# Key norms as rows: one product and a spread by DMA in a two-block transformer kernel

## Chip, core and metric

The kernel runs on one core of a Trainium2 chip. The metric is the device time of one launch in microseconds, the median of three runs. TensorE (PE) multiplies, VectorE (DVE), ScalarE (ACT) and GpSimd (POOL) work on vectors, and SyncE (SP) issues most of the DMAs.

## What is computed

A sequence of 512 tokens of width 1024 goes through two blocks of two layers each. In the first block a layer is a mixer, a cross attention over 256 memory tokens, and a gated FFN with a short convolution. The mixer of its second layer is a dilated attention with 8 heads of 128; the cross attention has 4 heads of 256. The change touches these two, in both layers for the cross attention:

```
def _rms(x, g):
    xf = x.astype(jnp.float32)
    y = xf * lax.rsqrt(jnp.mean(xf * xf, axis=-1, keepdims=True) + EPS)
    return (y * g.astype(jnp.float32)).astype(x.dtype)

def _odd_mixer(h, w_in, q_norm_g, k_norm_g, rel_bias, w_out):
    q, k, v = _split_cols(h @ w_in, (OD_OUT, OD_OUT, OD_OUT))
    q = _rms(_split_heads(q, DSA_HEADS), q_norm_g)
    k = _rms(_split_heads(k, DSA_HEADS), k_norm_g)
    o = _dilated_attention(q, k, _split_heads(v, DSA_HEADS), rel_bias)
    return _merge_heads(o).astype(h.dtype) @ w_out

def _memory_cross_attention(h, mem_h, w_q, w_kv, q_norm_g, k_norm_g, w_o):
    q = _rms(_split_heads(h @ w_q, XA_HEADS), q_norm_g)
    mk, mv = _split_cols(mem_h @ w_kv, (XA_HEADS * XA_HD, XA_HEADS * XA_HD))
    mk = _rms(_split_heads(mk, XA_HEADS), k_norm_g)
    ...
```

The norm of a key is one factor for each head and token. The second block (another attention, convolution and pooling) is not touched.

## The kernel before

Activations lie feature-major: 128 features on the partitions, tokens along the free axis. Weights come as units of 1 MB (128 x 2048 f32), which SP loads into two buffers `raw`. ScalarE rounds each unit into `wH`, VectorE subtracts (`wL = raw - wH`, line 1688), and TensorE multiplies three times for each tile (high x high, high x low, low x high; line 460). A job is 256 output columns, written to one half of the PSUM tile `G`; `job_done` tells the readers, `job_free` TensorE that the half is free, `wl_ready` that a unit is split. A unit is split when the job two before the one that uses it is done. The order is written out by hand for each engine, and each engine works in order. The counted helper `step` of ScalarE and VectorE waits for a job, reads it, and splits a unit.

Squares for norms: ScalarE squares a job's output into `sq`, and TensorE sums the square over the partitions by products with a single column of ones (`stats`). The result has tokens on the partitions, one column for each head and group of 128 tokens. VectorE makes the mean (`rstd`, `rstd_raw`, into `ms`), and GpSimd takes it to the power -1/2 into `rsb` (keys) or `rsq` (queries), line 2703. A query factor is used like that, as a scalar of a partition. A key factor has to vary along the free axis: `columns` on VectorE (line 1817) copies the columns of one head from `rsb` into `wide`, and `spread` on TensorE (line 552) transposes each column, broadcast to 128 x 128, so that every partition of `psT` gets the row. VectorE then multiplies the keys with `psT` (line 2275 in the mixer, 2371 in the cross attention).

Mixer of the second layer: jobs 0 to 3 are keys, 4 to 7 queries, 8 and later values. After the squares' products of jobs 5 to 8 TensorE does two heads (two spreads of four transposes). The attention follows; its first score waits for `kv_ready`.

Cross attention: jobs 0 to 3 are keys, 4 to 6 values, over 256 memory tokens, so each is half as long as another job; then come four query jobs. Beside jobs 1 to 4 the norm tiles of x are made, two for each job: VectorE scales (`norm`, line 1834), ScalarE rounds (line 1284), GpSimd subtracts (line 2711). After job 6 the key norms are finished, and after each query job TensorE makes one spread of two transposes. GpSimd's program at this place is `norm()`, then the key norms, then those of the queries:

```
norm(m_h[l], m_l[l], M)
norm()
rstd(rsb, 8)
for j in range(4):
    rstd(rsq, ST, ST * j)
```

Of the kernel before, what the change touches and what calls it, by code (L numbers as in the profile page):

```python
# [15 lines left out]
F32 = mybir.dt.float32  # L16
F32R = mybir.dt.float32r
I32 = mybir.dt.int32
ALU = mybir.AluOpType
# [192 lines left out]
def program(nc, a, out, scratch):  # L212
    ctx = contextlib.ExitStack()
    with ctx:
# [56 lines left out]


# [6 lines left out]
        KX, MV, XQ, XP, XPT = 12, 16, 20, 28, 32  # L279

# [3 lines left out]
        OQ, OK, OV, OE, OP, OPT = 0, 8, 16, 24, 32, 36  # L284

# [73 lines left out]
        b33_in, b33_mask = sem("b33_in"), sem("b33_mask")  # L359
        bias_sub, bias_exp, bias_sum, bias_ln, bias_row, bias_out = (  # L360
# [79 lines left out]
        def _(pe):  # L440
# [101 lines left out]
            def spread(w=S, o=None, pair=False):  # L542
# [11 lines left out]
                c.bc.off += 1  # L554

# [159 lines left out]
            for l in range(2):  # L715
# [164 lines left out]
                else:  # L880
                    for j in range(9):
# [8 lines left out]
                        if 5 <= j <= 8:  # L890

                            spread()
                            spread()
# [98 lines left out]
                for j in range(7):  # L992
# [9 lines left out]
                    if 1 <= j <= 4:  # L1002
                        stats("pair", j - 1, ntt=2, added=7 * l + j)
                keys_read = c.stat.v
                for j in range(4):
                    plain(h_op, operand=normed if j == 0 else None)
                    spread(w=M)
# [237 lines left out]
        def _(act):  # L1245
# [109 lines left out]

            def ffn(l, gain, final=False):
# [81 lines left out]
            for l in range(2):  # L1438
# [52 lines left out]
                else:  # L1491
# [5 lines left out]
                    for j in range(9):  # L1497
                        step(square if j < 8 else None)
                    probs = lambda r: ws[:, OP + r % 4, 0:(r % ST + 1) * P]
# [39 lines left out]
                for j in range(7):  # L1539
                    step((lambda g: square(g[:, :, 0:M], M)) if j < 4 else None)  # L1540
                    if 1 <= j <= 4:
                        heads(h_tiles[2 * j - 2:2 * j])
                for j in range(4):
# [136 lines left out]
        def _(dve):  # L1680
# [133 lines left out]
            def columns(first, n=ST):  # L1814
# [3 lines left out]
                c.bc.off += 1  # L1818

# [234 lines left out]
            for l in range(2):  # L2054
# [201 lines left out]
                else:  # L2256
                    rstd(4, ST, D)
                    by_token(1)
                    for j in range(9):
                        if j < 4:  # L2260
                            step(squared(j, store(ws[:, OK + 2 * j:OK + 2 * j + 2, :])))
                        elif j < 8:
                            if j == 4:
                                rstd_raw(4, rsb, 1, P)
                                first = c.bc.off
                                columns(0)
                                columns(4)
# [3 lines left out]
                        if 5 <= j <= 8:  # L2271

                            dve.wait_ge(rb_ready, c.bc.v)
                            for h in (2 * j - 10, 2 * j - 9):
                                ins = V.tensor_tensor(ws[:, OK + h, :], ws[:, OK + h, :], psT[:, (first + h) % 2, :], ALU.mult)
                            if j < 8:
                                for h in (2 * j - 8, 2 * j - 7):
                                    columns(4 * h)
                            else:
# [70 lines left out]
                for j in range(7):  # L2350
                    if j < 4:
                        step(squared(j, store(kx[:, 2 * j:2 * j + 2, :], lambda g: g[:, :, 0:M])))
                    else:
                        step(values(j - 4))
                    if j < 4:
                        add_pair(j, M)
                    if 1 <= j <= 4:
                        norm(lambda k: x[:, k, :], lambda k: col1(l, "xa", k), tiles=range(2 * j - 2, 2 * j))
                rstd(4, 8, 256)
# [514 lines left out]
```

## Time and profile before

| what | value |
|---|---|
| median of 3 runs | 3120.78 us (3120.57 to 3122.59) |
| span of the profiled execution, first to last instruction | 3119.4 us |
| PE busy | 99% |
| DVE, ACT, POOL busy | 50%, 34%, 8% |
| mean granted clock of TensorE | 0.997 |
| HBM read | 291 MB, 95 GB/s over the span |

The page gives no other duration of the profiled execution than its span, which is 1.4 us below the median. Matmuls are pipelined, and the busy time of one reaches into the next, so TensorE's rows are read by their start times. `[idle ... <-X]` at the end of a row is the time that the engine sat idle ahead of it, and what released it.

### The profile page before, as it was taken

How to read it: one execution, taken by the hardware profiler on the slowest of the kernel's cores; microseconds unless marked ns; L12 is line 12 of the kernel's file. 1: busy time of each engine (PE TensorE's matmuls, PEld its weight loads, DVE VectorE, ACT ScalarE, POOL GpSimd, SP SyncE). 2: the span in 40 equal slices, each digit the busy share in tenths (PEclk: the TensorE clock that was granted, in tenths of full speed). 3: DMA queues.
4: the chain of work that ended last, by engine and by line, in shares of the span. 5: the costliest groups of instructions: out<-in, count | busy, mean ns of one | idle time of the engine just before them, and what ended most of it. 6: DMA issues, size and time to landing. Idle time of an engine off the chain costs nothing.

```text
span 3119.4 us, 37101 instructions
## 1 busy us (share of the span) xinstructions
PE 3097.3 (99%) x15540; PEld 2594.3 (83%) x15540; DVE 1563.7 (50%) x1889; ACT 1063.2 (34%) x1155; POOL 237.6 (8%) x139
## 2 busy tenths in 40 slices
PE   9999999999999999999999999999999999999999
PEld 7798988888889798888888778888888878888887
DVE  7564555554335554555435764544433766444432
ACT  3223343443223433444323332333323332333321
POOL 0002100010000020010000000111000000100100
PEclk9999999999999999999999999999999999999999
DMA  4412412223321131222233122222232322222222
GB/s 170 115 55 73 144 55 90 99 94 108 120 97 68 48 142 55 85 99 99 95 108 116 58 92 101 90 99 93 103 108 89 95 82 95 95 95 96 94 106 95
DMA packets 47567, 297.72 MB, mean 95 GB/s; under 512 B 7075, under 2 KB 7331, under 8 KB 13396
## 3 DMA queue, kind: packets, MB, share of 16 engines
q1 hardware_dynamic: 42336, 285.91, 25.9%
q10 hardware_dynamic: 5108, 10.02, 1.4%
q8 instruction: 96, 1.57, 0.2%
q14 instruction: 27, 0.22, 0.0%
HBM read 291.16 MB, written 4.75 MB: 95 GB/s over the span
## 4 chain that ended last, share of the span: by engine, by line
PE 91%; DVE 5%; ACT 2%; issue 1%; DMA 0%; ACTq 0%; POOL 0%; DVEq 0%; SPq 0%
PE G L460 83%; DVE wL L1688 1%; ACT wH L1255 1%; PE psS L816 1%; DVE mxt L1920 1%; PE psS L520 1%; PE psS L1017 1%; PE psS L1134 0%; PE G L1143 0%; PE G L1024 0%; PE psT L552 0%; DVE ws L2477 0%; PE psT L1170 0%; PE G L1058 0%; PE psS L949 0%
## 5 line engine op out<-in xcount | busy, mean ns | idle before, releaser
L460 PE MATMUL G<-hH,wH 128*128 128x512 f32 x2560 | 1015.4, 397 | 9.1 <-DVE wL L1688 3.9
L460 PE MATMUL G<-hH,wL 128*128 128x512 f32 x2560 | 998.8, 390 | 0.0
L460 PE MATMUL G<-hL,wH 128*128 128x512 f32 x2560 | 997.7, 390 | 0.0
L1688 DVE TENSOR_TENSOR wL<-raw,wH 128x2048 fp32r<-128x2048 f32 x260 | 626.5, 2410 | 634.3 <-ACT wH L1255 634.0
L460 PE MATMUL G<-wsr,wH 128*128 128x512 f32 (+1 forms) x2512 | 745.9, 380 | 0.4
L1255 ACT ACTIVATE wH<-raw 128x2048 fp32r<-128x2048 f32 x263 | 501.7, 1908 | 591.7 <-PE G L460 573.1
L460 PEld LDWEIGHTS G<-hH,wH 128*128 128x128 f32 x2560 | 481.5, 188 | 124.1 <-issue 20.3
L460 PEld LDWEIGHTS G<-hH,wL 128*128 128x128 f32 x2560 | 481.0, 188 | 102.3
L460 PEld LDWEIGHTS G<-hL,wH 128*128 128x128 f32 x2560 | 481.9, 188 | 97.9 <-issue 1.2
L460 PEld LDWEIGHTS G<-wsr,wH 128*128 128x128 f32 x2512 | 464.3, 189 | 91.0 <-issue 1.5
L460 PE MATMUL G<-wsr,wL 128*128 128x512 f32 (+1 forms) x1256 | 476.1, 379 | 0.0
L460 PEld LDWEIGHTS G<-wsr,wL 128*128 128x128 f32 x1256 | 236.9, 189 | 44.5
L2725 POOL TENSOR_TENSOR wsr<-sq,wsr 128x1024 f32 x44 | 105.9, 2406 | 841.0 <-ACT wsr L1377 841.0
L1377 ACT ACTIVATE wsr<-sq 128x1024 f32 x44 | 46.7, 1061 | 231.7 <-DVE sq L1943 231.7
L2703 POOL TENSOR_TENSOR rsb<-ms,neghalf 128x4 f32<-128x4 f32 (+4 forms) x21 | 37.5, 1788 | 1116.7 <-DVE ms L1742 956.0
L1346 ACT ACTIVATE ws<-ws,mxt 128x128 f32<-128x128 f32 (+3 forms) x96 | 54.0, 563 | 193.9 <-DVE mxt L1920 193.3
L1863 DVE TENSOR_TENSOR x<-x,G 128x1024 f32<-128x1024 f32 x38 | 46.4, 1221 | 146.0 <-PE G L460 146.0
L460 PE MATMUL G<-wH,hH 128*128 128x256 f32 x384 | 112.1, 292 | 0.0
L460 PE MATMUL G<-wL,hH 128*128 128x256 f32 x384 | 108.6, 283 | 0.0
L460 PE MATMUL G<-wH,hL 128*128 128x256 f32 x384 | 108.5, 283 | 0.0
L1811 DVE TENSOR_TENSOR sq<-G,hmask 128x1024 f32<-128x1024 f32 x44 | 53.8, 1222 | 90.6 <-PE G L460 90.3
L1811 DVE TENSOR_TENSOR tn<-G,hmask 128x1024 f32<-128x1024 f32 x44 | 53.9, 1225 | 86.3 <-PE G L460 85.9
(291 smaller groups left out, 2510.3 us busy)
## 6 DMA issues: line engine op xcount, KB each, us to landing
raw<-in_units SPq DMA_DIRECT2D x263, 1024.0 KB, 4.8
ws<-bias_rows SPq DMA_DIRECT2D x2, 1536.0 KB, 14.7
bias_rows<-ws ACTq DMA_DIRECT2D x1, 2560.0 KB
x<-in_x SPq DMA_DIRECT2D x4, 512.0 KB, 7.5
ws<-in_mem ACTq DMA_DIRECT2D x2, 1024.0 KB, 4.7
ws<-bias_rows ACTq DMA_DIRECT2D x1, 2048.0 KB, 8.2
out_x<-x SPq DMA_DIRECT2D x3, 512.0 KB, 7.1
ws<-in_decay ACTq DMA_DIRECT2D x1, 1280.0 KB, 7.6
```

What stands on the lines that cost most here:

```text
L460: mm = pe.matmul(o, mv if swap else wt, wt if swap else mv, start=first and n == 0, stop=last and n == 2)
L520: mm = pe.matmul(st[:, col:col + 1], lhs, ones[:, 0:1], start=True, stop=True)
L816: mm = pe.matmul(psS[:, n % 2, o:o + w], k_[:, ks:ks + P], q, start=True, stop=True)
L1017: mm = pe.matmul(psS[:, r % 2, 0:M], ws[:, XQ + 2 * h + t, qt * P:qt * P + P], kx[:, 2 * h + t, :], start=(t == 0), stop=(t == 1))
L1255: activation(wH[:, g.p, :], raw[:, g.p, :], ACT.Copy).then_inc(wh_ready, 1)
L1346: return activation(p_, p_, ACT.Exp, bias=mxt[:, r % 4:r % 4 + 1], accum_out=den[:, r % 4:r % 4 + 1])
L1377: activation(aH[:, bass.ds(i * 2, 2), :], sq[:, 1], ACT.Copy).then_inc(ffn_h, 1)
L1688: V.tensor_tensor(wL[:, g.p, :], raw[:, g.p, :], wH[:, g.p, :].bitcast(F32), ALU.subtract)\
L1811: V.tensor_tensor(dst, g, rb_pair, ALU.mult).then_inc(job_free, 1)
L1863: V.tensor_tensor(x[:, 2 * jj:2 * jj + 2, :], x[:, 2 * jj:2 * jj + 2, :], g, ALU.add)\
L2703: W.tensor_tensor(dst[:, at:at + cols], ms[:, at:at + cols], neghalf[:].to_broadcast([P, cols]), ALU.pow)\
L2725: W.tensor_tensor(aL[:, bass.ds(i * 2, 2), :], sq[:, 1], aH[:, bass.ds(i * 2, 2), :].bitcast(F32), ALU.subtract).then_inc(ffn_ready, 1)
```

## The change

The key norms are turned into rows by one product. VectorE marks that `rsb` is complete (`key_columns`, semaphore `kcols_ready`); TensorE multiplies `rsb` (its columns as weights) with the identity, which gives 32 rows of 128 in the mixer (8 heads x 4 groups) and 8 rows in a cross attention; VectorE copies them from `psT` to `rows`, a part of `wide`. ScalarE writes them to a DRAM tensor, waits for that, and reads them back to all 128 partitions (2 MB into `ws` tiles 36 to 43 in the mixer, 0.5 MB into tiles 32 and 33 in the cross attention). VectorE multiplies the keys with these tiles. The spreads and column copies of the keys go. In the mixer the multiplies move to jobs 7 and 8 and take two heads each. In the cross attention VectorE finishes the key norms ahead of its step of job 5, and TensorE does its product behind job 5.

```
@@ TensorE @@
+            def key_rows(n, nth):
+
+                pe.wait_ge(kcols_ready, nth)
+                pe.matmul(psT[0:n, 0, 0:P], rsb[:, 0:n], ident[:], start=True, stop=True).then_inc(krows_done, 1)
...
@@ TensorE, mixer @@
-                        if 5 <= j <= 8:
-
-                            spread()
-                            spread()
+                        if j == 5:
+                            key_rows(32, 2)
@@ TensorE, cross attention @@
                     if 1 <= j <= 4:
                         stats("pair", j - 1, ntt=2, added=7 * l + j)
+                    if j == 5:
+                        key_rows(8, 1 + 2 * l)
                 keys_read = c.stat.v
                 for j in range(4):
                     plain(h_op, operand=normed if j == 0 else None)
-                    spread(w=M)
...
@@ ScalarE @@
+            def key_norms(n, nth, at):
+
+                act.wait_ge(krows_ready, nth)
+                act.dma_start(rows_out[0:n, :], rows[0:n, :]).then_inc(krows_out, 16)
+                act.wait_ge(krows_out, 16 * nth)
+                act.dma_start(flat(at, n // 4), rows_out[0:n, :].rearrange("n p -> (n p)").unsqueeze(0)
+                              .to_broadcast([P, n * P])).then_inc(kn_in, 16)
...
@@ ScalarE: mixer, then cross attention, behind step j @@
+                        if j == 5:
+                            key_norms(32, 2, OKN)
...
+                    if j == 5:
+                        key_norms(8, 1 + 2 * l, KN)
...
@@ VectorE @@
+            def key_columns():
+
+                V.memset(tick[:, 0:1], 0.0).then_inc(kcols_ready, 1)
+
+            def key_rows(n, nth):
+
+                dve.wait_ge(krows_done, nth)
+                V.tensor_copy(rows[0:n, :], psT[0:n, 0, 0:P]).then_inc(krows_ready, 1)
...
@@ VectorE, mixer @@
                             if j == 4:
                                 rstd_raw(4, rsb, 1, P)
-                                first = c.bc.off
-                                columns(0)
-                                columns(4)
+                                key_columns()
...
-                        if 5 <= j <= 8:
-
-                            dve.wait_ge(rb_ready, c.bc.v)
-                            for h in (2 * j - 10, 2 * j - 9):
-                                ins = V.tensor_tensor(ws[:, OK + h, :], ws[:, OK + h, :], psT[:, (first + h) % 2, :], ALU.mult)
...
+                        if j == 5:
+                            key_rows(32, 2)
+                        elif j >= 7:
+                            dve.wait_ge(kn_in, 32)
+                            for h in range(4 * j - 28, 4 * j - 24, 2):
+                                ins = V.tensor_tensor(ws[:, OK + h:OK + h + 2, :], ws[:, OK + h:OK + h + 2, :],
+                                                      ws[:, OKN + h:OKN + h + 2, :], ALU.mult)
@@ VectorE, cross attention @@
                 for j in range(7):
+                    if j == 5:
+                        rstd(4, 8, 256)
+                        key_columns()
                     if j < 4:
                         step(squared(j, store(kx[:, 2 * j:2 * j + 2, :], lambda g: g[:, :, 0:M])))
                     else:
                         step(values(j - 4))
+                    if j == 5:
+                        key_rows(8, 1 + 2 * l)
...
-                rstd(4, 8, 256)
-                first = c.bc.off
-                columns(0, 2)
...
                 for j in range(3):
-                    columns(2 * j + 2, 2)
                     step(queries(j))
                     add_pair(j, S)
-                    dve.wait_ge(rb_ready, c.bc.v - 1)
+                    dve.wait_ge(kn_in, 16 + 32 * l)
                     ins = key_scale(j)
```

TensorE at the end of job 5 of the first layer's cross attention, before (line 460 is the job's product; `wsr` holds the memory's norm tiles here):

```order
1515 L460 MATMUL G<-wH,wsr 128x256 x2
1516 L460 MATMUL G<-wL,wsr 128x256
1517 L460 MATMUL G<-wH,wsr 128x256 [waits job_free,wl_ready]
1518 L460 MATMUL G<-wH,wsr 128x256
1519 L460 MATMUL G<-wL,wsr 128x256
```

and of the changed kernel:

```order
1515 L467 MATMUL G<-wH,wsr 128x256 x2
1516 L467 MATMUL G<-wL,wsr 128x256
1517 L566 MATMUL psT<-ident,rsb 8x128 [waits kcols_ready]
1518 L467 MATMUL G<-wH,wsr 128x256 [waits job_free,wl_ready]
1519 L467 MATMUL G<-wH,wsr 128x256
```

The 8-weight product and its wait stand between job 5 and job 6.

VectorE at the same place, from the norm tiles beside job 4 on, before (`ws<-G` is the read of a job, 1742 the mean of the key norms, 1817 the columns):

```order
278 L1834 SCALAR_TENSOR_TENSOR tn<-x,par,psT 128x512 [waits nl_ready,rb_ready]
279 L1834 SCALAR_TENSOR_TENSOR tn<-x,par,psT 128x512 [waits nl_ready]
280 L1724 COPY ws<-G 128x2x256 [waits job_done]
281 L1688 TENSOR_TENSOR wL<-raw,wH 128x2048 [waits wh_ready]
282 L1724 COPY ws<-G 128x2x256 [waits job_done]
283 L1688 TENSOR_TENSOR wL<-raw,wH 128x2048 [waits wh_ready]
284 L1742 TENSOR_SCALAR ms<-psS 128x8 [waits sq_used]
285 L1817 COPY wide<-rsb 128x2 [waits rb_ready,rs_ready]
286 L1817 COPY wide<-rsb 128x2 [waits rb_ready]
```

and of the changed kernel:

```order
278 L1866 SCALAR_TENSOR_TENSOR tn<-x,par,psT 128x512 [waits nl_ready,rb_ready]
279 L1866 SCALAR_TENSOR_TENSOR tn<-x,par,psT 128x512 [waits nl_ready]
280 L1765 TENSOR_SCALAR ms<-psS 128x8 [waits sq_used]
281 L1845 MEMSET tick 128x1 [waits rs_ready]
282 L1747 COPY ws<-G 128x2x256 [waits job_done]
283 L1711 TENSOR_TENSOR wL<-raw,wH 128x2048 [waits wh_ready]
284 L1850 COPY wide<-psT 8x128 [waits krows_done]
285 L1747 COPY ws<-G 128x2x256 [waits job_done]
286 L1711 TENSOR_TENSOR wL<-raw,wH 128x2048 [waits wh_ready]
```

The mean and the mark (which waits for GpSimd's `rs_ready`) have moved from behind step 6 to between the norm tiles and the read of job 5.

ScalarE there, of the changed kernel (1295 rounds norm tiles, 1266 a unit); before, only the two rows of DMA are missing:

```order
95 L1295 ACTIVATE hH<-tn 128x512 [waits tn_ready] x2
96 L1266 ACTIVATE wH<-raw 128x2048 [waits job_done,raw_in1]
97 L1370 DMA norm_rows<-wide 8x128 [waits krows_ready]
98 L1372 DMA ws<-norm_rows 128x1024 [waits krows_out]
99 L1266 ACTIVATE wH<-raw 128x2048 [waits job_done,raw_in0]
```

The rounding of the unit behind job 6 now stands behind two waits.

## Rows read from the trace of the kernel before

**Rows 1.** The page's part 1: busy us, share of the span, instructions.

```profile
PE 3097.3 (99%) x15540; PEld 2594.3 (83%) x15540; DVE 1563.7 (50%) x1889; ACT 1063.2 (34%) x1155; POOL 237.6 (8%) x139
```

**Rows 2.** Timeline (start us, us, engine, line), PE: first of job 6, of query job 0.

```profile
1142.33 0.40 PE L460 MATMUL G<-wH,wsr 128*128 128x256 f32 x2
...
1148.24 0.50 PE L460 MATMUL G<-hH,wH 128*128 128x512 f32 x1
```

**Rows 3.** Timeline, VectorE, second layer's cross attention: step 5.

```profile
1143.30 0.68 DVE L1724 COPY ws<-G 128x512 f32<-128x512 f32 x1
1145.89 2.29 DVE L1688 TENSOR_TENSOR wL<-raw,wH 128x2048 fp32r<-128x2048 f32 x1 [1.91 <-ACT wH L1255]
```

**Rows 4.** Timeline, PE: a round of spreads in the mixer and in the cross attention.

```profile
924.74 1.07 PE L552 MATMUL psT<-ident,wide 128*128 128x128 f32 x8
925.57 0.47 PE L460 MATMUL G<-hH,wH 128*128 128x512 f32 x1
...
1170.37 0.38 PE L552 MATMUL psT<-ident,wide 128*128 128x128 f32 x2
1170.59 0.39 PE L516 MATMUL psS<-ones,sq 128*128 128x1 f32 x3
```

**Rows 5.** Timeline, ScalarE in the mixer: squares of jobs 4, 5 and 6.

```profile
910.51 1.02 ACT L1271 ACTIVATE sq<-G 128x1024 f32<-128x1024 f32 x1 [9.90 <-PE G L460]
...
923.24 1.02 ACT L1271 ACTIVATE sq<-G 128x1024 f32<-128x1024 f32 x1 [9.90 <-PE G L460]
...
936.77 1.02 ACT L1271 ACTIVATE sq<-G 128x1024 f32<-128x1024 f32 x1 [10.71 <-PE G L460]
```

**Rows 6.** Line 552 alone: duration ns min/median/max, first and last start.

```profile
L552 PE MATMUL psT<-ident,wide x136: 270/272/303, 25.9 to 2770.5; 128*128 128x128 f32 x136
```

**Rows 7.** Timeline, VectorE in the mixer: columns, key multiplies of job 8, first score.

```profile
918.35 0.24 DVE L1817 COPY wide<-rsb 128x4 f32<-128x4 f32 x2
...
968.66 1.28 DVE L2275 TENSOR_TENSOR ws<-ws,psT 128x512 f32<-128x512 f32 x2
...
978.78 0.35 DVE L2290 SCALAR_TENSOR_TENSOR ws<-psS,rsq,ws 128x128 f32<-128x128 f32 x1 [1.81 <-PE psS L949]
```

**Rows 8.** DMA issues: queue, count, KB each, median us to landing.

```profile
ws<-bias_rows SPq DMA_DIRECT2D x2, 1536.0 KB, 14.7
...
ws<-bias_rows ACTq DMA_DIRECT2D x1, 2048.0 KB, 8.2
...
ws<-in_pool_inv ACTq DMA_DIRECT2D x2, 512.0 KB, 3.5
...
fwr<-in_units ACTq DMA_DIRECT2D x2, 32.0 KB, 3.5
```

**Rows 9.** Timeline, VectorE: an operation of 1024 columns on SBUF alone.

```profile
1097.57 1.23 DVE L1753 TENSOR_TENSOR sq<-sq 128x1024 f32<-128x1024 f32 x1 [1.13 <-ACT sq L1271]
```

**Rows 10.** Timeline, GpSimd: norm tiles 6 and 7, then the power of the key norms.

```profile
1143.47 2.56 POOL L2711 TENSOR_TENSOR hL<-tn,hH 128x512 fp32r<-128x512 f32 x2 [3.56 <-ACT hH L1284]
1152.77 1.64 POOL L2703 TENSOR_TENSOR rsb<-ms,neghalf 128x8 f32<-128x8 f32 x1 [6.74 <-DVE ms L1742]
```

**Rows 11.** Timeline, GpSimd, first layer: norm tiles 6 and 7.

```profile
351.09 2.55 POOL L2711 TENSOR_TENSOR hL<-tn,hH 128x512 fp32r<-128x512 f32 x2 [3.57 <-ACT hH L1284]
```

**Rows 12.** Timeline, PE: two products with idle time ahead of them.

```profile
9.98 0.50 PE L460 MATMUL G<-hH,wH 128*128 128x512 f32 x1 [2.48 <-DVE wL L2030]
...
1044.87 0.49 PE L949 MATMUL psS<-ws 128*128 128x128 f32 x2 [0.87 <-DVE mxt L1920]
```

**Rows 13.** Stretches: us, busy PE, PEld, DVE, ACT, POOL; granted clock; DMA share; GB/s.

```profile
7.00:13.00 6.00, 3.52 (x18) 2.82 (x17) 4.81 (x7) 5.45 (x8) 0.00 (x0) 1.00 1.04 429
...
1045.00:1052.00 7.00, 6.17 (x27) 4.95 (x28) 5.39 (x15) 4.24 (x13) 0.00 (x0) 0.76 0.00 0
1066.00:1076.00 10.00, 10.00 (x41) 8.44 (x41) 2.53 (x3) 3.63 (x4) 0.69 (x1) 0.66 0.26 79
...
282.00:286.00 4.00, 4.00 (x16) 3.32 (x16) 1.10 (x1) 2.85 (x2) 0.00 (x0) 0.57 0.00 0
```

More of the change, by code:

```diff
@@ L270, in program @@
         st = psS[:, 0, 0:64]
+        rows = wide[0:32, 1, S - P:S]
+        rows_out = nc.dram_tensor("norm_rows", (32, P), F32, kind="Internal").ap()
         QR, KR, V0, RG, SD, GQ, KEY, CUM, GI, GG, DEC, RST = 0, 4, 8, 12, 16, 19, 23, 27, 31, 35, 39, 43
@@ L279, in program @@
         KX, MV, XQ, XP, XPT = 12, 16, 20, 28, 32
+        KN = 32
         MEMT, MH, ML = (4, 24), (0, 36), (8, 40)
@@ L284, in program @@
         OQ, OK, OV, OE, OP, OPT = 0, 8, 16, 24, 32, 36
+        OKN = 36
         FQ, FK, FV, FP, CDEC, FNC, FPT, CX, CB, CC, PX_, PINV, PL = 0, 4, 8, 12, 42, 16, 24, 32, 34, 36, 38, 40, 42
@@ L359, in program @@
         b33_in, b33_mask = sem("b33_in"), sem("b33_mask")
+        kcols_ready, krows_done, krows_ready = sem("kcols_ready"), sem("krows_done"), sem("krows_ready")
+        krows_out, kn_in = sem("krows_out"), sem("kn_in")
         bias_sub, bias_exp, bias_sum, bias_ln, bias_row, bias_out = (
@@ L2270, in _ @@
                             step(tokens(ov[:, :, (j - 8) * 256:(j - 8) * 256 + 256], 1))
-                        if 5 <= j <= 8:
-                            dve.wait_ge(rb_ready, c.bc.v)
-                            for h in (2 * j - 10, 2 * j - 9):
-                                ins = V.tensor_tensor(ws[:, OK + h, :], ws[:, OK + h, :], psT[:, (first + h) % 2, :], ALU.mult)
[L2276 to L2279, printed above, removed]
+                        if j == 5:
[5 more added lines that the diff above has]
+                                                      ws[:, OKN + h:OKN + h + 2, :], ALU.mult)
+                            if j == 8:
                                 ins.then_inc(keys_ready, 1)
@@ L2371, in key_scale @@
                     return V.tensor_tensor(kx[:, 2 * j:2 * j + 2, :], kx[:, 2 * j:2 * j + 2, :],
-                                           psT[:, (first + j) % 2, 0:M].unsqueeze(1).to_broadcast([P, 2, M]), ALU.mult)
+                                           flat(KN, 2)[:, j * M:j * M + M].unsqueeze(1).to_broadcast([P, 2, M]), ALU.mult)
                 def query_norm(j):
@@ L2403, in between @@
                     if s_ == 0:
-                        dve.wait_ge(rb_ready, c.bc.v)
                         key_scale(3).then_inc(last_ready, 1)
```

## The prediction

> **What bounds the kernel now.** I read the page first. TensorE is busy for 99% of the span, every other engine for half or less [rows 1], so a microsecond that TensorE gives up is a microsecond of the kernel, and a microsecond that it stands still is one too. Busy times of its products say little about their price, since they overlap; the price is the distance from one start to the next. So the second view is TensorE's timeline, which I read by starts. The third is the timeline of VectorE, GpSimd and ScalarE around the two places that the change touches, to see how far each of them is behind TensorE when its result is wanted. The last is the granted clock in short stretches, since the change may make TensorE pause.
>
> The mixer of the second layer has room: between two jobs (12.7 us) VectorE and ScalarE idle for most of the time. The key and value jobs of the cross attention have none: they take about 6 us each, one 1 MB unit has to be split for each, and the three other engines pass the norm tiles on to each other beside that. There VectorE runs behind TensorE. TensorE starts job 6 at 1142.33 and the first query job at 1148.24 [rows 2], while VectorE reads job 5 only at 1143.30 and ends the split for the first query job at 1148.18, which is 1145.89 + 2.29 [rows 3].
>
> **Removed products.** In the mixer four rounds of eight transposes go. One round lies between the starts 924.74 and 925.57, 0.83 us [rows 4]; the distance of two squares of ScalarE grows from 12.73 to 13.53 us where a round lies between them [rows 5], 0.80 us. I take 0.81: 4 x 0.81 = 3.2 us. In each cross attention four rounds of two go. One round lies between 1170.37 and 1170.59, 0.22 us [rows 4], so 2 x 4 x 0.22 = 1.8 us. All of this is on TensorE and therefore on the path: together -5.0 us. The busy mean of 272 ns for one [rows 6] would make it much more, and is taken up among the rivals.
>
> **Added products.** Three products of 128 columns with 32 or 8 weights. The nearest row is a transpose, 0.83 / 8 = 0.10 us; one that is alone costs up to its own 0.27 [rows 6]. I take 0.3 us for the three (0.1 to 0.8).
>
> **The mixer's chain.** The row product stands where the first round of spreads stood, at 924.7 [rows 4]; the norms it needs are scaled at 918.3, where the columns are made now [rows 7]. No wait there. VectorE copies the rows after the split of job 5, about 928.5. ScalarE waits for that, writes 16 KB, waits for the landing, and issues the 2 MB spread. It would next be wanted at 936.77 [rows 5], so it has 8 us; the 32 KB transfer on its queue lands in 3.5 us [rows 8]. The spread of 2 MB must be there when VectorE multiplies at job 7, about 955.5. The nearest transfer is the 2 MB read from scratch at 8.2 us; the slowest of its kind, 1.5 MB beside weight units, took 14.7 [rows 8]. From 932 that gives 940 to 952 (19.6 us for 2 MB at the slower rate). Hidden, at 3 us left in the worst case. The weight units behind it on the same DMA engines are wanted two jobs later, and are hidden too. The key multiplies become four of 1024 columns, two of them at job 8. A 1024-column one from SBUF lasts 1.23 [rows 9], so two take 2.3 to 2.5 us where two of 512 took 1.28 [rows 7]; that delays the query norms by 1.1 us, and TensorE reaches the first score 0.8 us sooner. Before, VectorE idled for 1.81 us ahead of the first score row [rows 7]. 1.1 + 0.8 = 1.9: cost 0.1 at most, taken as nothing. The multiplies of the cross attention read a copy in SBUF in place of PSUM and keep their size.
>
> **The cross attention's chain: the price.** Here the order of the two engines does not fit. TensorE has the row product between job 5 and job 6, and it waits for VectorE's mark. VectorE makes that mark after the reciprocal root of the key norms, which now stands at the head of its step 5, after the norm tiles of step 4. Those tiles end at 1143.30 [rows 3]: already 1 us after job 6 should have started. Then the mean goes to GpSimd, which works in order and has the low halves of tiles 6 and 7 ahead of it: they run from 1143.47 for 2.56 us, to 1146.03 [rows 10]. The power of 8 columns takes 1.64 us [rows 10], so it ends about 1147.7; with the mark and the product itself TensorE starts job 6 at about 1148.0 to 1148.1 in place of 1142.33. That is 5.7 us of standing still, bounds 5.4 (mark and product overlap fully) and 6.2 (0.3 us more for two handovers). The first layer shows the same picture 792.4 us earlier: GpSimd's tiles begin at 351.09 [rows 11]. So 2 x 5.7 = 11.4 us.
>
> What else is delayed behind this wait? VectorE's read of job 5 moves from 1143.30 to about 1147.8, its split for the first query job ends at about 1150.7, and TensorE wants it at 1142.33 + 5.7 + 5.9 = 1153.9: covered by the delay itself. ScalarE waits, behind its split of step 5, for VectorE's copy of the rows (1151), for the write (3.5 us), and is wanted again when job 6 ends, at 1153.9: about 1 us late, on a split that is needed a whole query job (11 us) later. The 0.5 MB spread lands by about 1161 (3.5 us for that size, and 8.2 for four times as much [rows 8]), ahead of the first key multiply at about 1171. Nothing there. The old wait of VectorE for the same power, at 1152.77 [rows 10], lay inside the first query job; it was hidden and gives nothing back.
>
> **The clock.** A pause can bring a second cost here, a stretch at 1.2 GHz in place of 2.4. After 0.87 us of idle time ahead of 1044.87 (and another such pause behind it) [rows 12] the mean granted clock of 1045 to 1052 is 0.76, that is 7 x 0.24 = 1.7 us lost; after stretches of one-column products once 4 x 0.43 = 1.7 and once 10 x 0.34 = 3.4 [rows 13]. So the lower level costs 1.7 us or twice that. Part of it may fall into the pause itself. I take 1.7 us for each of the two pauses of 5.7 us: 3.4 us, bounds 0 and 6.8. But the trace also has a pause of 2.48 us, ahead of 9.98 [rows 12], with a granted clock of 1.00 around it [rows 13]. The Trainium skill, page "TensorE: Matmul & The Clock Gate", section "HAM oscillation — how this bites in real kernels", says that a long enough gap puts the engine back to the half-rate state, and that the cost is paid again at each such gap. By that rule the sum keeps both 1.7; by the row of the early pause alone it would keep neither, and the change would cost 6.7 us.
>
> **The sum.** -5.0 + 0.3 + 11.4 + 3.4 = +10.1 us. The profiled execution has a span of 3119.4 us; the median of the three runs is 3120.8, so about 1.4 us lie outside of it or between executions. Span 3129.5, time 3130.9 us: +0.32%. With all bounds at one side it is 10.8 + 0 - 5.1 + 0.1 = +5.8 and 12.4 + 6.8 - 4.9 + 0.8 = +15.1.
>
> **Rivals.**
> - The clock holds through the pauses: 3120.8 + 6.7 = 3127.5. For it speaks the early pause of 2.48 us; against it the stretches at the lower level, one of which follows much shorter pauses.
> - The lower level lasts twice as long, as at 1066 to 1076, or ScalarE's two waits come late on top (a write that takes over 5 us and a spread near 15 us): +13.5 to +16, 3134 to 3137. For it: one stretch of the three shown lasted so long.
> - Not slower: the transposes cost more than their distance. If each of the 48 gave back its busy 0.27 us, the gain would be 13.0 us in place of 5.0, and the sum 10.1 - 8.0 = +2.1, or -1.3 with the clock holding: 3119.5 to 3123. It decides at a price of 0.31 us for each (10.1 / 48 above the 0.10 taken). Against it speaks the distance of ScalarE's squares, which shows 0.80 us for eight.
> - The product does not hold TensorE up, because the mark is there before 1142.33: 3120.8 - 4.7 = 3116.1. For this GpSimd would have to be through 5.4 us sooner, and VectorE to reach the mean before its own norm tiles. No row shows that.
>
> **How the numbers follow.** The forecast (pauses with one or part of one clock stretch, 3128 to 3134) gets 0.70, the clock holding 0.10, the longer case 0.11, the dear transposes 0.05, no pause 0.04. The range 3126 to 3136 leaves out the last two and half of the longer case, about 0.15. About 0.2% (6.2 us) is what a measurement of this kernel can tell from no change. The forecast and the longer case lie above 3127.0, the clock case on its edge; dear transposes and no pause mostly within. Slower 0.85, the same 0.12, faster 0.03.
>
> **What the profile after would show.** TensorE idle for 5 to 6 us ahead of its 8-weight product in both cross attentions, put down to VectorE's mark or GpSimd's power; job 6 starting within 0.3 us after the power's end; granted clock near 0.5 for some 3 us of the ten that follow. In the mixer, squares 12.7 us apart at jobs 5 to 7 and no wait ahead of the 32-weight product. VectorE without a wait for the spread of the rows. The prediction fails if GpSimd does the power ahead of the two tiles, if the clock behaves otherwise than at 1045, or if TensorE's idle time at the first score of the mixer's attention grows by over half a microsecond.

## The result and the profile after

| | median us | lowest to highest | executions |
|---|---|---|---|
| before | 3120.78 | 3118.72 to 3122.59 | 7 |
| changed | 3131.05 | 3129.77 to 3135.09 | 7 |

The ratio is 1.0036, with a 95% interval of 1.0026 to 1.0045: the changed kernel is 10.3 us slower. In a later comparison the same two kernels stood at 3132.96 and 3121.62 us, again 1.0036. The profiled execution of the changed kernel took 3133.16 us, with a span of 3131.2 us, so 2.0 us lie outside the span. Its lines have new numbers: the products of the jobs are at line 467 (before: 460), the row product is at 566, the mark `tick` at 1845, the copy of the rows at 1850, the write and the spread at 1370 and 1372.

First the share of TensorE and its waits. This is the page's part 1 of the changed kernel (to be held against [rows 1]):

```profile
PE 3098.7 (99%) x15498; PEld 2595.3 (83%) x15498; DVE 1562.4 (50%) x1875; ACT 1063.1 (34%) x1155; POOL 237.4 (8%) x139
```

There are 42 products fewer: 48 transposes are gone, and 6 are recorded for three row products, two for each. TensorE's busy time is no shorter. The view of waits of the changed kernel, TensorE alone (us in total, times, longest), has a new first line; the ones under it are much as before:

```profile
PE psT L566 <- DVE tick L1845: 10.5, 2, 5.3
PE G L467 <- DVE wL L1711: 3.3, 5, 1.2
PE psS L959 <- DVE mxt L1952: 2.8, 3, 1.4
```

That is the two pauses that the prediction spoke of, one for each cross attention. What stands around the second, in the timeline of TensorE of the changed kernel (the last product of job 5, the row product, job 6, the first query job):

```profile
1147.44 0.28 PE L467 MATMUL G<-wL,wsr 128*128 128x256 f32 x1
1152.98 0.59 PE L566 MATMUL psT<-ident,rsb 128*8 128x128 f32 x2 [5.26 <-DVE tick L1845]
1153.51 0.80 PE L467 MATMUL G<-wH,wsr 128*128 128x256 f32 x2
...
1161.12 0.40 PE L467 MATMUL G<-hH,wH 128*128 128x512 f32 x1
```

and the two engines that it waits for, VectorE and GpSimd, in the same kernel and stretch:

```profile
1148.55 0.16 DVE L1765 TENSOR_SCALAR ms<-psS 128x8 f32<-128x8 f32 x1
1152.85 0.69 DVE L1747 COPY ws<-G 128x512 f32<-128x512 f32 x1 [4.13 <-issue]
1152.87 0.06 DVE L1845 MEMSET tick<- 128x1 f32 x1
```

```profile
1148.72 2.49 POOL L2741 TENSOR_TENSOR hL<-tn,hH 128x512 fp32r<-128x512 f32 x2 [3.56 <-ACT hH L1295]
1151.18 1.63 POOL L2733 TENSOR_TENSOR rsb<-ms,neghalf 128x8 f32<-128x8 f32 x1
```

The chain is the forecast one. VectorE makes the mean right behind its norm tiles, at 1148.55; before, it read job 5 at that place, at 1143.30 [rows 3]. So this stretch lies 5.25 us later than before, and I compare times after that shift. GpSimd does the two tiles first, then the power, which ends at 1152.81. The mark follows at 1152.87 and releases TensorE. Job 6 starts at 1153.51; before it would have been 1142.33 + 5.25 = 1147.58 [rows 2], so it is 5.9 us late.

Then look at the length of job 6, from its start to that of the first query job: 1161.12 - 1153.51 = 7.61 us, where it took 5.91 before [rows 2]. Nothing waits in it. The first layer, timeline of TensorE of the changed kernel:

```profile
358.87 0.59 PE L566 MATMUL psT<-ident,rsb 128*8 128x128 f32 x2 [5.26 <-DVE tick L1845]
359.39 0.80 PE L467 MATMUL G<-wH,wsr 128*128 128x256 f32 x2
...
366.48 0.40 PE L467 MATMUL G<-hH,wH 128*128 128x512 f32 x1
```

Here it is 7.09 us. Stretches of 12 us around the two pauses (us; busy time of the five engines; granted clock; DMA share; GB/s):

```profile
352.00:364.00 12.00, 6.74 (x44) 6.11 (x43) 5.66 (x8) 3.06 (x3) 4.09 (x3) 0.86 0.32 117
1148.00:1160.00 12.00, 7.02 (x41) 6.59 (x42) 3.79 (x6) 3.06 (x3) 4.08 (x3) 0.72 0.51 176
```

The clock was at its upper level all through the same places of the kernel before. The means of 12 us make 12 x 0.14 = 1.7 us and 12 x 0.28 = 3.4 us of granted clock lost, more than the fall cost: in the second layer it began in the pause itself, where it costs nothing (first microsecond with less than the full clock):

```profile
1150.00:1151.00 1.00, 0.00 (x0) 0.00 (x0) 0.00 (x0) 1.00 (x1) 1.00 (x1) 0.86 1.04 442
```

It was back by 1158. In the first layer it fell only as TensorE took up work again. Over whole executions the mean granted clock was 0.995 for the changed kernel (12 executions, each 0.994 to 0.996) and 0.997 for the one before.

The mixer of the second layer: ScalarE's timeline of the changed kernel, jobs 5 to 7. The row product lies in the first distance.

```profile
932.85 1.02 ACT L1282 ACTIVATE sq<-G 128x1024 f32<-128x1024 f32 x1 [9.90 <-PE G L467]
...
938.22 0.34 ACTq L1370 DMA_DIRECT2D norm_rows<-wide  x1
942.79 0.33 ACTq L1372 DMA_DIRECT2D ws<-norm_rows  x1
945.97 1.02 ACT L1282 ACTIVATE sq<-G 128x1024 f32<-128x1024 f32 x1 [10.30 <-PE G L467]
...
958.70 1.02 ACT L1282 ACTIVATE sq<-G 128x1024 f32<-128x1024 f32 x1 [9.90 <-PE G L467]
```

945.97 - 932.85 = 13.12 us with the row product in it, 958.70 - 945.97 = 12.73 with nothing in it. Before, it was 13.53 with a round of transposes [rows 5]. So each round was worth 0.80 us, and the 32-weight product costs 0.39 without any wait. ScalarE waited 4.6 us for its own 16 KB write, had issued the spread by 943.1, and was not wanted before 945.97. The spreads in the view of DMA issues of the changed kernel (KB each, median us to landing):

```profile
ws<-norm_rows ACTq DMA_DIRECT2D x1, 2048.0 KB, 7.0
...
ws<-norm_rows ACTq DMA_DIRECT2D x2, 512.0 KB, 3.6
```

The one of 2 MB landed at about 949.8. Its reader comes at 963.76, and VectorE did not wait (timeline, VectorE, changed kernel, job 8 and the first score):

```profile
976.24 2.35 DVE L2307 TENSOR_TENSOR ws<-ws 128x1024 f32<-128x1024 f32 x2
...
984.44 0.19 DVE L1799 TENSOR_TENSOR rsq<-rsq,rbc 128x32 f32<-128x32 f32 x1 [5.53 <-POOL rsq L2733]
984.70 0.06 DVE L2314 MEMSET tick<- 128x1 f32 x1
984.75 0.88 DVE L2328 TENSOR_SCALAR ws<-G,rbc 128x256 f32<-128x256 f32 x2
```

One more wait came out of it, a small one. TensorE's timeline at the first two scores, changed kernel:

```profile
985.10 0.39 PE L959 MATMUL psS<-ws 128*128 128x128 f32 x2
985.77 0.35 PE L467 MATMUL G<-wH,hH 128*128 128x256 f32 x1 [0.28 <-DVE ws L2328]
...
988.71 0.60 PE L959 MATMUL psS<-ws 128*128 128x256 f32 x2
```

and in the kernel before, TensorE:

```profile
978.36 0.39 PE L949 MATMUL psS<-ws 128*128 128x128 f32 x2
978.50 0.36 PE L460 MATMUL G<-wH,hH 128*128 128x256 f32 x1
...
981.46 0.60 PE L949 MATMUL psS<-ws 128*128 128x256 f32 x2
```

VectorE's reading of the value half, in the kernel before:

```profile
976.09 0.88 DVE L2298 TENSOR_SCALAR ws<-G,rbc 128x256 f32<-128x256 f32 x2
```

From score to score it was 3.10 us and is 3.61. The product behind the first score writes a value half whose PSUM has to be read first, by line 2328, and that reading is now late: it cost 0.5 us.

### The profile page after: what moved, and what is told of

Same layout as the page of the kernel before. It is cut to its first block, busy times and chain, and to the rows that moved or that the text cites. A ratio compares the mean times of both kernels' runs of the same rounds, so it can differ in the third digit from the quotient of the medians.

```text
span 3131.2 us, 37006 instructions
## 1 busy us (share of the span) xinstructions
PE 3098.7 (99%) x15498; PEld 2595.3 (83%) x15498; DVE 1562.4 (50%) x1875; ACT 1063.1 (34%) x1155; POOL 237.4 (8%) x139
## 4 chain that ended last, share of the span: by engine, by line
PE 89%; DVE 6%; ACT 3%; issue 2%; POOL 0%; DMA 0%; ACTq 0%; DVEq 0%; SPq 0%
PE G L467 82%; ACT wH L1266 1%; DVE wL L1711 1%; DVE mxt L1952 1%; PE psS L828 1%; PE psS L527 1%; PE psS L1028 1%; PE psS L1145 0%; PE G L1154 0%; PE G L1035 0%; DVE ws L2507 0%; PE psT L1181 0%; PE G L1069 0%; ACT ws L1357 0%; DVE ws L2320 0%
```

## The experiments

The theory to be tested: the change gives back 5.0 us of transposes; it loses two pauses of 5.7 us because TensorE's order has the 8-weight product where its norms are not there yet; and it loses another 3.4 us to the clock that falls in the pauses. Rivals: the transposes were dearer than their distance (then the pauses would have to cost more than seen); the fall of the clock costs nothing beyond the pause; the wait can't be got rid of by order alone, since something else on VectorE or ScalarE is late next.

**The mixer's half alone.** The cross attention keeps its transposes:

```diff
-                    if j == 5:
-                        key_rows(8, 1 + 2 * l)
                 keys_read = c.stat.v
                 for j in range(4):
                     plain(h_op, operand=normed if j == 0 else None)
+                    spread(w=M)
```

> The mixer has the row product and the DMA, the cross attention keeps its spreads and columns. My theory (the mixer's part is hidden and pure gain): squares of jobs 4 to 5, 6, 7 and 8 are 13.1 and 12.7 us apart, no wait for the spread, 3.2 us removed and 0.4 added for the product as the profile of the changed kernel shows it: -2.8 us, about 3118. A rival by which the mixer's DMA or its later query norms cost something would show 3120 or more and a wait ahead of the first score over 0.5 us.

Measured: 3119.76 us against 3121.26, ratio 0.9995 (0.9986 to 1.0004). A gain of 1.5 us where 2.8 was expected, and the interval holds both that and nothing. The trace of this kernel has the wait of 0.28 us behind the first score too, as the changed kernel has, which takes 0.5 of the 2.8.

**The cross attention's half alone.** The mixer keeps its transposes:

```diff
                         if j == 5:
-                            key_rows(32, 2)
+                        if 5 <= j <= 8:
+                            spread()
+                            spread()
```

> The cross attention has the row product behind job 5, the mixer keeps its spreads. My theory (the whole loss is here): two pauses of TensorE of 5.3 us ahead of the 8-weight product, two stretches at the lower clock worth 1.7 us or twice that, 1.8 us of transposes removed: +12 to +15 us, about 3134. A rival (a good part of the loss comes from the mixer) would show under 3131.

Measured: 3135.11 against 3121.26, ratio 1.0045 (1.0031 to 1.0058): +13.9 us. The whole loss is in this half, with its two waits of 5.3 us at the row product. The falls of the clock were dearer here than in the changed kernel: from the row product to the first query job it took 8.66 and 7.86 us, and 6.16 is what the same stretch takes at the full clock (the second filled kernel, below), so they cost 2.5 + 1.7 = 4.2 us. With that the terms make -1.8 + 11.4 + 4.2 = +13.8. The two halves add up to +12.4 (13.9 - 1.5), the changed kernel measured 10.3 and, in the later comparison, 11.3; the intervals, of some 3 to 4 us each way, allow that.

**What a transpose costs.** The kernel before, with each transpose of the key norms done four times, so 144 more:

```diff
-                            spread()
-                            spread()
+                            spread(reps=4)
+                            spread(reps=4)
...
-                    spread(w=M)
+                    spread(w=M, reps=4)
```

> The kernel before, with each transpose of the key norms done four times (48 become 192; the result is unchanged). It prices a transpose by addition, at a size well above the noise. Distance of starts (0.10 us each): 144 x 0.104 = +15 us, 3136. Busy time (0.27 us each): +39 us, 3160. If a part of them hid behind other waits it would be under +10.

Measured: 3136.93 against 3120.89, ratio 1.0047 (1.0034 to 1.0061): 16.0 us, or 0.11 us each. ScalarE's squares in this kernel, with 32 transposes between them:

```profile
928.99 1.02 ACT L1272 ACTIVATE sq<-G 128x1024 f32<-128x1024 f32 x1 [9.90 <-PE G L460]
945.14 1.02 ACT L1272 ACTIVATE sq<-G 128x1024 f32<-128x1024 f32 x1 [13.33 <-PE G L460]
```

16.15 - 12.73 = 3.42 us for 32, 0.107 each. The busy mean of 272 ns [rows 6] overstates the price two and a half times. That refutes the rival of the dear transposes.

**The pause filled, first try.** 40 plain products of 128 columns, which nobody reads, ahead of the 8-weight product, so that TensorE works where it stood still:

```diff
                     if j == 5:
+                        for n in range(40):
+                            pe.matmul(psS[:, 1, 0:P], ident[:], ident[:], start=True, stop=True)
                         key_rows(8, 1 + 2 * l)
```

> The changed kernel, with 40 products of 128 columns (identity by identity, 0.10 us each, 4.2 us in all, into a free part of psS) ahead of the waiting product of each cross attention; they add nothing to the result. They fit into the pause of 5.3 us, which is set by VectorE's mark. Theory of the clock (a pause of 5.3 us brings on a stretch at 1.2 GHz that costs 1.7 to 3.4 us): job 6 starts at the same distance from job 5, the granted clock stays at 1.00 behind it, and the time falls by 2 to 5 us against the changed kernel, to 3127 or 3129. Rival (the clock falls for another reason, or the fall costs nothing): the same time as the changed kernel, 3131; if the products delay the mark or do not fit, above it.

Measured: 3134.86 against 3121.26, ratio 1.0043 (1.0029 to 1.0056), above the changed kernel, where 3127 to 3129 was expected. The products had been priced like transposes, at 0.10 us. TensorE's timeline of this kernel:

```profile
1146.40 9.10 PE L1016 MATMUL psS<-ident 128*128 128x128 f32 x80
1155.42 0.39 PE L566 MATMUL psT<-ident,rsb 128*8 128x128 f32 x2
```

The 40 are recorded as 80 and take 9.1 us, 0.23 each, so they ran far beyond the mark at 1151.72. As a test of the clock it is indirect: the row product starts 3.7 us behind the mark, where in the changed kernel it is 0.1, so TensorE lost some 3.5 us more in each layer, 7 in all; but the time is only 3.8 above the changed kernel's 3131.05, which was measured in another comparison. The granted clock was 1.00 in both stretches.

**The pause filled, second try.** 22 of the products in place of 40, 5.1 us, and the changed kernel itself beside it on the same chip:

```diff
-                        for n in range(40):
+                        for n in range(22):
```

> The changed kernel with 22 plain products of 128 columns put ahead of each 8-weight row product, on numbers that nobody reads. The earlier filled run showed that such a product takes 0.227 us, so that 40 of them (9.1 us) ran beyond the pause; 22 take 5.0 us and end inside the pause of 5.3 us. Nothing else moves. Theory (the two drops of the granted clock are a cost of the pauses: 1.7 us behind the first, 3.4 behind the second, about half of it inside the pause): granted clock 1.00 around 350 to 370 and 1148 to 1160, a rest of the wait of 0.2 to 0.4 us ahead of the row product, and 3 us less than the changed kernel on this chip, about 3128. Rival (the drops cost nothing that the pause did not already cost): the time of the changed kernel, 3131.

> The changed kernel itself, on the same chip as the filled run, so that the two are compared in the same rounds. All theories: 3131, 1.003 to 1.004 of the kernel before, two waits of 5.3 us ahead of the 8-weight row products.

Measured: filled 3128.76 (11 executions), changed 3132.96 (5), before 3121.62; the ratios to before are 1.0024 (1.0015 to 1.0033) and 1.0036 (1.0022 to 1.005). The medians lie 4.2 us apart, but the two intervals overlap; the traces tell more. Stretches of the filled kernel:

```profile
352.00:364.00 12.00, 11.64 (x100) 11.23 (x99) 5.42 (x8) 3.06 (x3) 4.11 (x3) 1.00 0.37 124
1148.00:1160.00 12.00, 11.64 (x94) 11.01 (x93) 4.05 (x7) 3.09 (x4) 4.11 (x3) 1.00 0.47 171
```

and its TensorE around the second row product:

```profile
1152.57 0.39 PE L566 MATMUL psT<-ident,rsb 128*8 128x128 f32 x2 [0.36 <-DVE tick L1847]
1152.89 0.50 PE L467 MATMUL G<-wH,wsr 128*128 128x256 f32 x2
...
1158.73 0.40 PE L467 MATMUL G<-hH,wH 128*128 128x512 f32 x1
```

The row product waits for the same mark as in the changed kernel. From its start to the first query job it is 1158.73 - 1152.57 = 6.16 us, and the same 6.16 in the first layer. In the changed kernel it was 1161.12 - 1152.98 = 8.14 and 366.48 - 358.87 = 7.61. So the pauses cost 1.98 + 1.45 = 3.4 us beyond their own length, through the clock; in the second trace of the changed kernel 1.91 + 1.32 = 3.2. The means of the spans are 3127.1 and 3130.0, 2.9 apart. The two profiled executions alone would not show it, with spans of 3128.9 and 3129.2: the kernel also falls to the lower level elsewhere, and not the same way in each execution. From 240 to 300 us and from 1020 to 1090 the mean granted clock was 0.89 and 0.95 in the filled one, 0.91 and 0.98 in the changed one, which is 3.3 us more lost in the filled one. The useless work fills the pause and does not shorten it, so the filled kernel is still 7.1 us slower than before.

**The product one job later.** The row product, VectorE's copy of the rows and ScalarE's two DMAs move from behind job 5 to behind job 6, three edits of the same form; VectorE's mean and mark stay ahead of its read of job 5:

```diff
-                    if j == 5:
+                    if j == 6:
                         key_rows(8, 1 + 2 * l)
```

> The changed kernel, with the row product, VectorE's copy of the rows and ScalarE's DMAs of the cross attention one job later, behind job 6. VectorE's mean and mark stay ahead of its step of job 5. It parts the two costs of the mark's late time: TensorE's own wait at the product, and VectorE's lateness with the split for the first query job. Theory: no wait at the product (mark at 1147.8 on the old time scale, job 6 ends at 1148.1), but TensorE waits 2.5 us for the split ahead of the first query job (ready at 1150.7): 3120.8 - 5.0 + 1.4 + 2 x 2.5 = 3122, with at most one short stretch at the lower clock. Rival (VectorE's lateness is harmless, only the wait of TensorE costs): 3117. Rival (the mark's wait is as long there): 3129 or more.

Measured: 3123.36 against 3121.26, ratio 1.0005 (0.9996 to 1.0014). The wait at the row product is gone, the clock is 1.00, and what is late next is seen in VectorE's timeline of this kernel:

```profile
1146.15 0.69 DVE L1747 COPY ws<-G 128x512 f32<-128x512 f32 x1 [4.20 <-issue]
1146.17 0.06 DVE L1845 MEMSET tick<- 128x1 f32 x1
1146.75 2.28 DVE L1711 TENSOR_TENSOR wL<-raw,wH 128x2048 fp32r<-128x2048 f32 x1
```

and TensorE's at the first query job:

```profile
1149.08 0.50 PE L467 MATMUL G<-hH,wH 128*128 128x512 f32 x1 [2.05 <-DVE wL L1711]
```

VectorE still stands for 4.2 us in front of GpSimd's power, with its read of job 5 and the split for the query job queued behind. That costs TensorE 2.05 us in each layer, 4.1 in all, against 11.4 + 3.4.

**The power ahead of the last two norm tiles.** The mean is made ahead of VectorE's norm tiles 6 and 7, and GpSimd takes the power before it subtracts them; the product stays behind job 5:

```diff
-                    if j == 5:
-                        rstd(4, 8, 256)
-                        key_columns()
...
+                    if j == 4:
...
+                        V.tensor_scalar(ms[:, 0:8], st[:, 0:8], 1.0 / 256, EPS, ALU.mult, ALU.add).then_inc(ms_ready, 1)
...
                     if 1 <= j <= 4:
                         norm(...)
+                    if j == 4:
+                        dve.wait_ge(rs_ready, c.stat.v)
+                        key_columns()
...
-                norm()
+                rstd(rsb, ST)
+                tails(h_h[0:6], h_l[0:6])
                 rstd(rsb, 8)
+                tails(h_h[6:8], h_l[6:8])
```

> The changed kernel, with the mean of the key norms made ahead of norm tiles 6 and 7 on VectorE, and GpSimd's power ahead of its low halves of tiles 6 and 7; the product stays behind job 5. Theory (the pause is the chain mean, GpSimd's two tiles, power): on the old time scale mean at 1142.1 to 1142.3, power to about 1144, mark behind VectorE's tiles at about 1144, so TensorE pauses 1.7 us and not 5.3, and the clock holds: 3120.8 - 5.0 + 1.2 + 2 x 1.9 = 3121. Rival (GpSimd's order does not matter, the pause comes from the wait's place or from DMA): still near 3130.

Measured: 3121.71 against 3120.89, ratio 1.0000 (0.9991 to 1.0009). TensorE's timeline of this kernel:

```profile
1141.75 0.39 PE L566 MATMUL psT<-ident,rsb 128*8 128x128 f32 x2 [1.57 <-DVE tick L1845]
1142.07 0.50 PE L467 MATMUL G<-wH,wsr 128*128 128x256 f32 x2
```

The pause is 1.6 us in place of 5.3, and the granted clock is 1.00 around it in both layers. What is left of it is the chain of mean and power, as GpSimd's row of this kernel shows:

```profile
1139.94 1.64 POOL L2738 TENSOR_TENSOR rsb<-ms,neghalf 128x8 f32<-128x8 f32 x1 [2.31 <-DVE ms L2392]
```

VectorE makes the mean at 1139.70, behind its split, and its two norm tiles are done before the power ends at 1141.58; the mark follows at 1141.64.

**Both together:** power first, and product behind job 6.

> As the kernel before this one in the list, with the product, the copy and the DMAs behind job 6 as well. Theory: neither TensorE nor VectorE is late, only the removed transposes and three products are left: 3120.8 - 5.0 + 1.2 = 3117; risk that the 0.5 MB arrives after VectorE wants it at the first query job, which shows as a wait for the spread. Rival (rows by DMA never beat the spreads, because the round trip costs elsewhere): 3120 or more.

Measured: 3117.80 against 3120.89, ratio 0.9990 (0.9981 to 0.9999). TensorE's row product has no wait any more:

```profile
1147.25 0.39 PE L566 MATMUL psT<-ident,rsb 128*8 128x128 f32 x2
```

and the waits for the splits (line 1711) are back at 3.3 us in 5, longest 1.2, as in the changed kernel.

**The product behind the first query job,** with the norms finished behind job 6 as in the kernel before, and the first key multiply put off by one query job:

```diff
                 keys_read = c.stat.v
                 for j in range(4):
                     plain(h_op, operand=normed if j == 0 else None)
+                    if j == 0:
+                        key_rows(8, 1 + 2 * l)
```

> The changed kernel, with the cross attention's key norms finished behind job 6 as in the kernel before, the product behind the first query job (where the first spread stood), and the key multiplies one query job later. GpSimd's order is untouched. Theory: every wait is covered by a whole query job of 11 us, so 3120.8 - 5.0 + 1.2 = 3117, no pause and no stretch at the lower clock in the cross attention. Rival: the two multiplies in a row or ScalarE's wait for the write (3.6 us) delay the second query job's split or the first scores: 3119 or more.

Measured: 3118.24 against 3120.89, ratio 0.9992 (0.9983 to 1.0001). No wait at the row product, no low clock in the cross attention. It needs no change of GpSimd's order and comes out 0.4 us from the kernel above, which the measurement doesn't tell apart. Only the one with the power first is below 1 with its whole interval. So rows by one product are worth about 3 us in this kernel by the medians (the intervals reach from 0 to 6), if TensorE is not made to wait for them. By the measured terms it would be 5.0 - 1.0 - 0.5 = 3.5.

## Why the prediction was right, and which of its terms were too small

It said 3130.9 us, and it was 3131.05. The mechanism was right, the two pauses and their length above all. That the numbers meet within 0.2 us is luck, as the interval is some 3 us wide each way and the terms that missed partly cancel. By its own terms, in us:

| step | predicted | measured | from |
|---|---|---|---|
| transposes removed | -5.0 | -5.0 | 0.80 a round; 0.107 each in the kernel with 144 more |
| row product in the mixer | +0.1 | +0.4 | 13.12 - 12.73 |
| mixer's chain, first score | 0 | +0.5 | 3.61 - 3.10 |
| two pauses, with the products behind them | +11.4 (+0.2) | +11.4 | 2 x (5.93 - 0.21) |
| clock | +3.4 | +3.4 | 8.14 + 7.61 - 2 x 6.16 |
| sum | +10.1 | +10.7 | medians: +10.3 and +11.3 |

The 5.93 is the delay of job 6 in the second layer, taken for both, as the wait is 5.26 us in either; 0.21 of it is the row product at the low clock, 0.53 us from its start to that of job 6, where the kernel with the power first has 0.32 at the full clock (its rows above). It is left to the line of the clock, which is the time from the row product to the first query job in the two layers, less that of the filled kernel.

**The pause** was right, and so was the way to it: GpSimd in order, tiles then power. Moved back by 5.25, the power ended at 1147.56 (predicted 1147.7), VectorE read job 5 at 1147.60 (1147.8), and job 6 started at 1148.26 (1148.0 to 1148.1). What it said would show, job 6 within 0.3 us of the power's end, did not: it was 0.70. The row product itself took 0.53 of that. The step that was too small is the term of the added products: "The nearest row is a transpose, 0.83 / 8 = 0.10 us", 0.3 for the three. A product is recorded as two here, and costs 0.39 in the mixer and 0.32 in each cross attention: 1.0 for the three, above the upper end of 0.8. The prediction counted two of them twice, inside the 5.7 and in the 0.3, which made its sum 0.2 too large; the mixer's, at 0.39 where 0.1 was taken, made it 0.3 too small. The same wrong price spoiled the first filled pause.

**The clock.** 1.7 us for each pause was taken from one row by analogy; it came to 1.98 and 1.45, in the changed kernel's second trace to 1.91 and 1.32, and with the cross attention's half alone to 1.70 and 2.50. The lower level lasted about 3.4 and 4.6 us from the row product on, where some 3 us were forecast. That a fall follows the pause was borne out; that it costs 1.7 was a fair guess from a thin base. Neither of the two rows that were weighed against each other repeats. In the changed kernel the wait of 0.87 us ahead of that score, now at 1052.14, brought no fall, and the early pause, now 1.87 us ahead of 9.96, did (windows of the changed kernel):

```profile
7.00:13.00 6.00, 4.13 (x18) 3.25 (x17) 4.67 (x7) 5.41 (x7) 0.00 (x0) 0.81 1.03 416
1050.00:1060.00 10.00, 7.42 (x44) 5.46 (x43) 8.23 (x22) 4.80 (x15) 0.00 (x0) 1.00 0.00 0
```

At that early place the filled kernel has a pause of 1.73 us, the first filled one 3.16, both at a clock of 1.00; with the cross attention's half alone it is 3.34 us, with a fall. So the length of a short pause alone did not decide, and one row of one execution could not settle the rival. The pauses of 5.3 us brought a fall in all six cases. With the power first the two pauses of 1.6 us brought none. By the Trainium skill, page "TensorE: Matmul & The Clock Gate", section "HAM oscillation — how this bites in real kernels", the cost is paid anew at each long gap: the trace agrees, both pauses of 5.3 us paid it. The rival in which the clock holds (3127.5) is refuted by the low clock in both places and by the filled kernel: that is the changed kernel with a clock that holds, and it is 3.4 us faster over the two stretches, and 2.9 us (by the means of the spans) to 4.2 us (by the medians) as a whole.

**The mixer's chain** missed, by a reason that can be named. The step was "Before, VectorE idled for 1.81 us ahead of the first score row [rows 7]. 1.1 + 0.8 = 1.9: cost 0.1 at most". Both shifts were right: the two multiplies took 2.35 in place of 1.28 us, and TensorE came 0.8 sooner. But the 1.81 is the room of the score row, and another waiter had less. The product behind the first score needs the value half read by VectorE at line 2298 (now 2328), which the score does not. In the kernel before that reading ended at 976.09 + 0.88 = 976.97 and was wanted at 978.50, so it had 1.53 us of room where the score row had 1.81. A shift of 1.9 leaves 0.4 of a wait; 0.5 was measured. The idle time at the first score grew by 0.28, below the half microsecond that I had set as the sign of failure; but the distance grew by 0.5.

**ScalarE.** The prediction had it 1 us late for the split behind job 6. It wasn't (timeline, ScalarE, changed kernel):

```profile
1155.95 0.29 ACTq L1370 DMA_DIRECT2D norm_rows<-wide  x1
1159.65 0.33 ACTq L1372 DMA_DIRECT2D ws<-norm_rows  x1
1161.40 1.92 ACT L1266 ACTIVATE wH<-raw 128x2048 fp32r<-128x2048 f32 x1 [10.30 <-PE G L467]
```

The write took 3.7 us (3.5 predicted), the spread was out by 1160.0, and the split then waited for TensorE, whose job 6 ran longer because of the clock. With the power first the wait did show: ScalarE's split behind job 6 started only at 1150.59, released by the write, where job 6 was through at 1147.92; it cost TensorE nothing, whose waits for the splits stayed at 3.3 us in 5. The spreads were hidden, as forecast, at 7.0 and 3.6 us (8.2 and 3.5 taken).

**The rivals.** Dear transposes: refuted by the kernel with each transpose done four times. A product that does not hold TensorE up: not this kernel, but the two later variants are that case, and they measured 3117.8 and 3118.2 where it was put at 3116.1; 1.2 us of the difference are the 0.7 for the products and the 0.5 at the first score that were missing, and the rest lies in the interval. These misses are below what the comparison can tell; only rows compared start to start show them.

What stays open: the mixer's half alone gave 1.5 us where its terms make 3.2 - 0.4 - 0.5 = 2.3, and the product behind job 6 cost 2.1 where they make 4.1 - 5.0 + 1.0 + 0.5 = 0.6. Both lie inside their intervals (some 2.8 us either way), and the runs do not tell whether there is something more.

## What to carry to other kernels

When work of a bound engine is moved into fewer instructions, ask first whether its operand is there at the new place: two products that came 5 us too early cost three times what 48 transposes had taken. Follow the operand through each engine that works in order (here VectorE's mean behind its tiles, GpSimd's power behind its tiles) and compare its time with the start of the moved instruction; then move the product behind a job, and the short producer ahead of long ones. And when a shift is held against slack, look for every waiter on that engine's queue: the nearest one, not the one named by the largest idle time, sets the room.

## What the runs showed of the hardware

- Plain fp32 products of 128 columns and 128 weights in a row (each recorded as two instructions) start 0.23 us apart; transposes of the same size, recorded as one each, 0.107 us. A single product with 8 or 32 weights between others cost 0.32 and 0.39 us.
- A pause of 5.3 us of TensorE brought a stretch at 1.2 GHz of its own each time, six times in three traces, which cost 1.3 to 2.5 us behind the pause; with the pause filled by useless products the granted clock stayed at 1.00 and this cost was gone. Pauses of 1.6 us, ended at 1141.75 and 351.91 in the kernel with the power first, brought none there. At the start of the kernel, near 10 us, pauses of 1.6 to 3.7 us brought one in some executions and none in others.
- A write of 4 or 16 KB to DRAM that its own queue's engine waits for took 3.3 to 4.2 us (4 KB) and 4.5 to 4.8 us (16 KB) from issue to the next issue; reading it back broadcast to 128 partitions took 3.6 us for 0.5 MB and 7.0 for 2 MB.
